# A decoder layer: first transfers reordered, block 1's input statistics on ScalarE, block 0 of h transposed ahead of the parameter rows

## The edit

Block 0 of x is followed at once by item 0 on SyncE's queue, and the parameter rows come behind it. ScalarE's queue now issues block 1 of x, the identity as a transfer of its own, gain and bias, and then the other six planes of constants. ScalarE forms block 1's sum and sum of squared deviations with two accumulating activations, and VectorE's `layer_norm` takes them in place of its own `bn_stats` and `bn_aggr`. TensorE transposes block 0 of h, then the parameter rows, then block 1; ScalarE's evacuations follow the same order. The diff is whole.

```diff
--- before.py
+++ after.py
@@ -133,6 +133,7 @@
         Yl = [r1[:, 2048 * i + 1024:2048 * i + 2048] for i in range(2)]
         inter = r1[:, 4096:4608].rearrange("p (h t) -> p h t", h=NH_R)
         aT = r1[:, 5120:6144].rearrange("p (c t) -> p c t", c=4)
+        ln_scratch = r1[:, 0:D]
         t_region = part(2048)
         dist_bias = t_region.rearrange("p (h s) -> p h s", h=NH_A)
         inner = t_region[:, 0:1024].rearrange("p (h c t) -> p h c t", h=NH_R, c=2)
@@ -217,7 +218,7 @@
 
 
         s_x = [sem("x_block0_loaded"), sem("x_block1_loaded")]; s_gb = [sem("ln_in_gain_loaded"), sem("ln_in_bias_loaded")]; s_par = sem("param_rows_loaded"); s_rp = sem("other_small_params_loaded"); s_rb = sem("bias_rows_loaded")
-        s_con = sem("consts_loaded"); s_lm = sem("level_masks_loaded")
+        s_con = sem("consts_loaded"); s_id = sem("identity_loaded"); s_st = sem("block1_stats_ready"); s_lm = sem("level_masks_loaded")
         s_w = [sem(f"weights_in_slot{i}") for i in range(WSLOTS + 3)]
         s_h = sem("h_ready"); s_hTp = sem("hT_in_psum"); s_hT = [sem("hT_block0_ready"), sem("hT_block1_ready")]
         s_prT = sem("params_in_psum"); s_pr = sem("params_ready")
@@ -360,6 +361,7 @@
         @block.sync
         def _(sp):
             sp.dma_start(h[:, 0, :], x[0, 0:P, :]).then_inc(s_x[0], 16)
+            sp.dma_start(slot(0, KD, N_IDX_COLS)[:, :, NH_I:N_IDX_COLS], stream[0][0]).then_inc(s_w[0], 16)
 
             sp.dma_start(prow[0:32, :], b_in[0, 0:4096].rearrange("(m p) -> m p", p=P)).then_inc(s_par, 16)
             sp.dma_start(prow[32:56, :], b_in[0, COL_GATE:COL_GATE + 3072].rearrange("(m p) -> m p", p=P)).then_inc(s_par, 16)
@@ -389,6 +391,8 @@
                     load_item(i, q, j)
 
             for n, (src, k, w) in enumerate(stream):
+                if n == 0:
+                    continue
                 if n == 1:
                     sp.wait_ge(s_rb, 16 * 4)
                 if n == 16:
@@ -399,10 +403,7 @@
                     load_item(0, 0, 2)
                 if n >= WSLOTS:
                     sp.wait_ge(s_turn, free_at[n - WSLOTS])
-                dst = slot(n, k, w)
-                if n == 0:
-                    dst = dst[:, :, NH_I:N_IDX_COLS]
-                sp.dma_start(dst, src).then_inc(s_w[n % WSLOTS], 16)
+                sp.dma_start(slot(n, k, w), src).then_inc(s_w[n % WSLOTS], 16)
             sp.wait_ge(s_turn, T_OUT)
             load_item(0, 0, 1)
             for q in range(1, 3):
@@ -510,17 +511,23 @@
                 else:
                     nc.scalar.copy(hT[:, 0:4, P:SEQ], banks(4).rearrange("p (k t) -> p k t", k=4)).then_inc(done[1], 1)
 
+            act.dma_start(h[:, 1, :], x[0, P:SEQ, :]).then_inc(s_x[1], 16)
+            act.dma_start(consts[:, 0, :], c_f32[:, 0, :]).then_inc(s_id, 16)
             for i, a in enumerate((ln_in_g, ln_in_b)):
                 act.dma_start(gb[:, i, :], a.rearrange("(a n) -> a n", a=1).to_broadcast((P, D))).then_inc(s_gb[i], 16)
-            act.dma_start(h[:, 1, :], x[0, P:SEQ, :]).then_inc(s_x[1], 16)
-            act.dma_start(consts[:, :, :], c_f32).then_inc(s_con, 16)
-
+            act.dma_start(consts[:, 1:7, :], c_f32[:, 1:7, :]).then_inc(s_con, 16)
+
+            act.wait_ge(s_x[1], 16)
+            link(nc.scalar.activation(ln_scratch, h[:, 1, :], ACT.Copy, accum_out=mv[:, 1, 0:1]))
+            link(nc.scalar.activation(mv[:, 2, 0:1], mv[:, 1, 0:1], ACT.Copy, scale=-1.0 / D))
+            nc.scalar.activation(ln_scratch, h[:, 1, :], ACT.Square, bias=mv[:, 2, 0:1], accum_out=mv[:, 1, 1:2]).then_inc(s_st, 1)
+
+            hT_out(s_hTp, s_hT, 0)
             act.wait_ge(s_prT, 1)
             nc.scalar.copy(params[:, 0:79], banks(6)[:, 0:79]).then_inc(s_pr, 1)
             nc.scalar.copy(dw.rearrange("p c k -> p (c k)"), banks(7)[:, 0:4 * TAPS]).then_inc(s_pr, 1)
             nc.scalar.copy(bdist[0:NH_A, :], banks(6)[0:NH_A, 128:512]).then_inc(s_bd, 1)
-            for b in range(TB):
-                hT_out(s_hTp, s_hT, b)
+            hT_out(s_hTp, s_hT, 1)
             act.wait_ge(s_pr, 2)
 
             act.wait_ge(s_lbv, 1)
@@ -745,17 +752,24 @@
 
             rs = [0]
 
-            def layer_norm(t, i, done, eps=EPS, stats_done=False, gb_ready=None, bias=gb[:, 1, :]):
-
-                if not stats_done:
-                    for half in range(2):
-                        step(V.bn_stats(stats[:, 2 * i + half, :], t[:, half * 512:(half + 1) * 512]))
-                sync()
-                link(V.bn_aggr(mv[:, i, :], stats[:, 2 * i:2 * i + 2, :].rearrange("p a s -> p (a s)")))
-                ask_rsqrt(rstd[:, i:i + 1], mv[:, i, 1:2], eps=eps)
+            def layer_norm(t, i, done, eps=EPS, stats_done=False, gb_ready=None, bias=gb[:, 1, :], by_scalar=False):
+
+                if by_scalar:
+                    dve.wait_ge(s_st, 1)
+                    ask_rsqrt(rstd[:, i:i + 1], mv[:, i, 1:2], scale=1.0 / D, eps=eps)
+                else:
+                    if not stats_done:
+                        for half in range(2):
+                            step(V.bn_stats(stats[:, 2 * i + half, :], t[:, half * 512:(half + 1) * 512]))
+                    sync()
+                    link(V.bn_aggr(mv[:, i, :], stats[:, 2 * i:2 * i + 2, :].rearrange("p a s -> p (a s)")))
+                    ask_rsqrt(rstd[:, i:i + 1], mv[:, i, 1:2], eps=eps)
                 if gb_ready:
                     dve.wait_ge(*gb_ready[0])
-                link(V.scalar_tensor_tensor(t, t, mv[:, i, 0:1], gb[:, 0, :], ALU.subtract, ALU.mult))
+                if by_scalar:
+                    link(V.scalar_tensor_tensor(t, t, mv[:, 2, 0:1], gb[:, 0, :], ALU.add, ALU.mult))
+                else:
+                    link(V.scalar_tensor_tensor(t, t, mv[:, i, 0:1], gb[:, 0, :], ALU.subtract, ALU.mult))
                 dve.wait_ge(s_pout, rs[0])
                 if gb_ready:
                     dve.wait_ge(*gb_ready[1])
@@ -763,7 +777,7 @@
 
             for b in range(TB):
                 dve.wait_ge(s_x[b], 16)
-                layer_norm(h[:, b, :], b, s_h, gb_ready=((s_gb[0], 16), (s_gb[1], 16)))
+                layer_norm(h[:, b, :], b, s_h, gb_ready=((s_gb[0], 16), (s_gb[1], 16)), by_scalar=(b == 1))
             dve.wait_ge(s_h, 2)
             step(V.memset(u_pad[:, :, 0:TAPS - 1], 0.0))
             dve.wait_ge(s_hTp, 2)
@@ -1183,15 +1197,15 @@
                 return ins
 
 
+            pe.wait_ge(s_id, 16)
+            transpose_h(s_h, s_hTp, 0)
             pe.wait_ge(s_par, 16 * 10)
             pe.wait_ge(s_rp, 16 * 4)
-            pe.wait_ge(s_con, 16)
             T.transpose(banks(6)[:, 0:79], prow[0:79, :], consts[0:79, 0, 0:79])
             for c in range(4):
                 T.transpose(banks(7)[:, c * TAPS:(c + 1) * TAPS], dw_rows[0:TAPS, c * P:(c + 1) * P], consts[0:TAPS, 0, 0:TAPS])
             T.matmul(banks(6)[0:NH_A, 128:512], relb[0:NBUCKET, :], buckets[0:NBUCKET, :], start=True, stop=True).then_inc(s_prT, 1)
-            for b in range(TB):
-                transpose_h(s_h, s_hTp, b)
+            transpose_h(s_h, s_hTp, 1)
 
 
             arrived(pe, 0)
```

## The program it belongs to

```python
def layer_norm(x, g, b):
    xf = x.astype(jnp.float32)
    mu = jnp.mean(xf, axis=-1, keepdims=True)
    var = jnp.mean(jnp.square(xf - mu), axis=-1, keepdims=True)
    return ((xf - mu) * lax.rsqrt(var + LN_EPS) * g + b).astype(x.dtype)

h = layer_norm(x, ln_in_g, ln_in_b)              # x: (1, 256, 1024) float32
proj = h @ w_in + b_in                           # w_in: (1024, 7620)
...                                              # split into the inputs of three mixers
y_conv = conformer_conv(conv_in, ...)
y_rnn = hgrn2(r_q, r_f, r_i, r_g, ...)
y_att = dsa_attention(a_q, a_c, i_q, i_k, i_w, ...)
g = jax.nn.sigmoid(gate_in).reshape(Bsz, S, N_BRANCH, D)
merged = g[:, :, 0] * y_conv + g[:, :, 1] * y_rnn + g[:, :, 2] * y_att
h = layer_norm(ALPHA * h + merged @ w_out, ln_mix_g, ln_mix_b)
h = layer_norm(ALPHA * h + moe(h, ...), ln_ffn_g, ln_ffn_b)   # 32 experts, top 4, and a shared one
```

## The kernel as it stood

| | before |
|---|---|
| median time, us (3 runs) | 660.07 |
| lowest to highest, us | 659.91 to 660.46 |
| median, standing for the profiled execution's own time (none was recorded), us | 660.07 |
| its span, us | 658.8 |
| TensorE busy, us (share) | 621.1 (94%) |
| VectorE busy, us (share) | 282.2 (43%) |
| ScalarE busy, us (share) | 150.5 (23%) |
| chain that ended last, TensorE's share | 88% |
| granted TensorE clock from 0 to 600 us | 1.00 |

### Profiler output for the unedited kernel

The page is one execution under the profiler, slowest core; times in us unless marked ns, Lnnn a source line. Parts: engine busy times, 40 slices in busy tenths (PEclk is TensorE's granted clock), DMA queues, the critical chain, the costliest instruction groups (busy, mean ns, idle before and its releaser), DMA issues.

```text
span 658.8 us, 8766 instructions
## 1 busy us (share of the span) xinstructions
PE 621.1 (94%) x3576; PEld 414.7 (63%) x3591; DVE 282.2 (43%) x572; ACT 150.5 (23%) x271; POOL 25.2 (4%) x34
## 2 busy tenths in 40 slices
PE   1999999999999999999998999999999999999982
PEld 0988888766899898888557644444444444444420
DVE  5205999778898714111146212222222222222226
ACT  0311113733212310110013022222222222222220
POOL 4010000000000000100000000000000000000001
PEclk9999999999999999999999999999999999999996
DMA  9993854240300183690783389999999999995201
GB/s 286 387 382 125 293 193 153 104 151 4 124 1 1 68 300 143 223 359 1 276 302 125 128 309 395 393 379 388 379 372 380 379 381 379 384 381 199 65 0 65
DMA packets 64961, 154.17 MB, mean 234 GB/s; under 512 B 1614, under 2 KB 2756, under 8 KB 64932
## 3 DMA queue, kind: packets, MB, share of 16 engines
q1 hardware_dynamic: 62868, 147.11, 60.9%
q0 software_dynamic: 1488, 4.62, 2.0%
q10 hardware_dynamic: 576, 2.03, 1.1%
HBM read 152.69 MB, written 1.06 MB: 233 GB/s over the span
## 4 chain that ended last, share of the span: by engine, by line
PE 88%; DVE 5%; ACT 2%; DMA 2%; issue 1%; POOL 0%; POOLq 0%; ACTq 0%; DVEq 0%
PE ps L1174 33%; PE ps L1466 17%; PE ps L1497 9%; PE ps L1435 7%; PE ps L1446 6%; PE ps L1182 5%; PE ps L1313 2%; DMA consts<-in_c_f 2%; PE ps L1400 2%; PE ps L1511 1%; PE ps L1483 1%; PE ps L1168 1%; PE ps L1286 1%; ACT pool L582 1%; PE ps L1210 1%
## 5 line engine op out<-in xcount | busy, mean ns | idle before, releaser
L1174 PE MATMUL ps<-hT,ring 128*128 128x256 f32 x864 | 192.0, 380 | 0.3 <-DVEq L906 0.3
L1174 PEld LDWEIGHTS ps<-hT,ring 128*128 128x128 f32 x864 | 163.0, 190 | 23.6 <-issue 2.2
L1466 PE MATMUL ps<-ring,pool 128*64 128x512 f32 x320 | 70.4, 592 | 0.0
L1111 DVE SCALAR_TENSOR_TENSOR pool<-ps,small,pool 128x512 f32<-128x512 f32 x32 | 24.0, 751 | 79.7 <-ACT pool L698 79.7
L1466 PEld LDWEIGHTS ps<-ring,pool 128*64 128x64 f32 x320 | 23.4, 137 | 45.2 <-issue 45.2
L1435 PEld LDWEIGHTS ps<-pool 128*128 128x128 bf16 x768 | 42.9, 98 | 13.2 <-issue 13.2
L854 DVE SCALAR_TENSOR_TENSOR pool<-pool 128x256 f32<-128x256 f32 x120 | 47.8, 479 | 0.3
L1435 PE MATMUL ps<-pool 128*128 128x128 bf16 x768 | 45.6, 219 | 0.9 <-issue 0.9
L1174 PE MATMUL ps<-pool,ring 128*128 128x256 f32 x192 | 45.4, 379 | 0.0
L1466 PE MATMUL ps<-pool 128*64 128x512 f32 x192 | 42.3, 593 | 0.0
L1174 PEld LDWEIGHTS ps<-pool,ring 128*128 128x128 f32 x192 | 36.5, 190 | 5.0
(11 more groups left out here) (244 smaller groups left out, 649.5 us busy)
## 6 DMA issues: line engine op xcount, KB each, us to landing
ring<-in_w_expert_gu SPq DMA_DIRECT2D x20, 2048.0 KB, 12.8
ring<-in_w_in SPq DMA_DIRECT2D x14, 2048.0 KB, 13.1
pool<-in_w_expert_gu SPq DMA_DIRECT2D x12, 2048.0 KB, 10.4
ring<-in_w_expert_dn SPq DMA_DIRECT2D x10, 2048.0 KB, 10.7
pool<-in_w_expert_dn SPq DMA_DIRECT2D x6, 2048.0 KB, 10.8
ring<-in_w_out SPq DMA_DIRECT2D x2, 2048.0 KB, 14.3
ring<-in_w_att_proj SPq DMA_DIRECT2D x1, 2048.0 KB, 7.4
ring<-in_w_conv_proj SPq DMA_DIRECT2D x1, 2048.0 KB, 7.8
```

The source lines that it names most:

```text
L1111: V.scalar_tensor_tensor(yo[:, half * 512:(half + 1) * 512], banks(half), slot_g[:, q_:q_ + 1], yo_terms[0][half], ALU.mult, ALU.subtract) ...
L1174: ins = T.matmul(dst, w[:, k, c0:c0 + m], src[:, k, :], start=(k == 0), stop=(k == nk - 1))
L1466: ins = T.matmul(banks(2)[e * CAP:(e + 1) * CAP, :], xT[:, k, e * CAP:(e + 1) * CAP], w[:, k, :], start=(k == 0), stop=(k == KD - 1))
```

## A guess before measuring

TensorE bound the kernel, first waiting for constants, then hardly stopping from the first projection. A projection 1.2 us later plus 0.2 us for identity packets and hand-over took 660.07 us to 661.5 us, range 659.2 to 663.0 us.

## On the chip

New time over old: 1.0062, so slower.

The changed kernel takes 664.22 us (median of 4 runs, 663.88 to 664.80) beside 659.99 us before in the same comparison (659.83 to 660.46). The ratio is 1.0062, 95% interval 1.0047 to 1.0076: slower by 3.1 to 5.0 us.

The account below looks back on a forecast made before the run.

Parts of the forecast that it names:

- What bounds the kernel there: At the start TensorE waits for constants until 14.22 us; moving the first projection's start (20.27 us) moves the end nearly as much.
- The threshold: First projection starts 4.2 us after the parameter rows land, so it is earlier only if they land before 16.0 us.
- The landing of the rows: Parameter rows, last in SyncE's queue behind the first weights, were estimated to land at 17.3 us.
- the forecast start, 21.5 us: First projection on TensorE starting at 21.5 us instead of 20.3 us, costing 1.2 us more.
- the prediction's own sum: Whole kernel: 660.07 us plus 1.4 us, from 1.2 us of later projection and 0.2 us added, gives 661.5 us.
- The later bias row, inside the same wait: Layer norm at the start: the later bias row delays h to about 17 us, within TensorE's wait for the rows.
- The 0.2 us added for the identity's small packets and a later hand-over: Extra cost at the kernel's start for the identity's own transfer and a later hand-over: 0.2 us.
- Reordering shifts bytes between queues and adds no throughput: DMA engines, full between 7 and 14.2 us, finish the same start bytes at 16.5 to 18.0 us.
- The way to the other side: Weights issued 4 us earlier get half the engines, rows land by 14.5 us, projection starts 18.7 us, kernel 658.5 us.

## Afterwards

### Why the prediction was right in its mechanism and wrong in its size

The main cause, shown: the first 1792 KB of weights, issued ahead of the ten small parameter-row transfers in SyncE's queue, held those rows back until 19.0 us, and in TensorE's program the transposes of the rows stand ahead of the first projection. That one move alone, made in the kernel before, took it from 660.09 us to 665.78 us (start of the first projection 25.83 us instead of 20.27 us); with it alone undone, the changed kernel took 659.07 us instead of 664.22 us. The order of gain and bias is not it: with gain and bias put first and the weights left ahead, the time was 665.04 us.

**What bounds the kernel there: right.** The prediction said that whatever moves the start of the first projection moves the end by nearly as much. The start moved by 3.00 us, one run of passes far behind it (at 241.63 us before) by 2.92 us, the span by 3.3 us. The median moved by 4.2 us; about 1 us of that is in no trace. Elsewhere the end followed less closely: with the weights put back behind the rows a start 0.92 us earlier was worth 0.40 us at those passes, and with the weights' move alone a start 5.56 us later cost 4.48 us there.

**The threshold: right.** It said that the projection starts 4.2 us after the rows have landed, and that they must land before 16.0 us for a gain. The weight load for the rows' transposes began at 19.04 us, the moment they were there, and the projection at 23.27 us, 4.2 us later.

**The landing of the rows: the step that failed.** It estimated 17.3 us, from the argument that the same bytes through full engines end at 16.5 to 18.0 us. The measured 19.0 us makes nearly all of the difference between the forecast start, 21.5 us, and the actual one, 23.27 us; put into the prediction's own sum it gives 663.2 us, and the last 1.0 us to the measured 664.22 us stays unplaced. The estimate lay ahead of the weights themselves, behind which the rows stood. These landed between 18.0 and 18.8 us in all eight kernels that were traced, whether issued at 1.2 us or at 5.3 us (18.0 us before, 18.8 us after the change), and rows that stood behind them in the queue came another 0.2 to 1.8 us later.

The engines were not full to the end, either. This is the DMA view of the kernel after, 15.5 to 19.2 us in 40 slices (busy tenths of the 16 engines, then what they moved):

```profile
DMA  9999886452339998643999898999989999999999
GB/s 363 435 360 363 258 294 216 153 197 97 130 116 255 144 205 144 125 144 122 255 299 299 324 299 332 349 459 415 404 329 365 376 399 465 421 399 421 354 399 465
```

From 15.9 to 17.3 us the engines moved 97 to 294 GB/s where the kernel before moved 388 GB/s. SyncE's next strip of weights was issued at 15.60 us, about 1.9 us later than before, since it waits for four small rows on GpSimd's queue, and the last of these was itself held up (10.0 us of wait instead of 8.0 us). That the gap alone put the rows at 19 us is not shown, and a run speaks against it: with gain and bias first and the weights still ahead, the next strip was issued at 14.11 us, the engines stayed full (363 GB/s over the same 15.5 to 19.2 us, against 299 GB/s), and the rows landed at 19.85 us. What fixes the landing of such small transfers behind a large one to better than 2 us stays open; in the three kernels that had them so, they came at 19.0, 19.85 and 19.97 us.

**"The later bias row, inside the same wait": nearly, but by no margin.** It put h at about 17 us. The bias row landed at 15.77 us, block 0 of h was ready at 17.2 us, and its transposes ended at 19.27 us, as late as the rows landed. With the bias row 5.6 us earlier the kernel was no faster, so it is a second, equal hold and not a second loss.

**The 0.2 us added for the identity's small packets and a later hand-over: not there.** The identity landed at 7.3 us, ten microseconds before TensorE used it, and the way from the rows to the projection took the forecast 4.2 us.

**"Reordering shifts bytes between queues and adds no throughput": right.** The weights issued 4.1 us earlier landed 0.8 us later.

**The way to the other side: refuted.** It needed rows at 14.5 us; with the weights ahead of them the rows never came before 16.98 us, not even on the other queue.

That the queue's order matters was shown by moving the ten row transfers to the other queue with the weights still first: they landed at 16.98 us instead of 19.97 us, and the time fell from 665.78 us to 663.40 us. The Trainium skill, "DMA: Bandwidth & Descriptors", section "Queues, rings and completion order", says that an engine consumes each ring's descriptors in order and takes turns between the queue rows that have work. By that rule the rows must wait out the weights in their own queue and only share time with another's, and the two runs agree: 3.0 us less wait, and not none.

What the parts are worth, by the start of the first projection: the weights ahead of the rows cost 3.9 us inside the changed kernel (19.35 to 23.27) and 5.6 us in the kernel before (20.27 to 25.83). Where the rows are late, transposing block 0 of h ahead of them saves 1.6 us: one block's transposes stand behind the rows (1.90 us) in place of two (3.48 us). Without the weights' move the rest of the change gains 0.9 us at that point, and 1.0 us in the median time (ratio 0.9987, 0.9975 to 0.9999, so barely clear of none); with gain and bias put first as well, nothing (660.53 us, ratio 1.0004).

### What to carry to other kernels

Before a large transfer is moved ahead in a queue, list what stands behind it in that queue and which engine cannot go on without it: kilobytes that gate an engine belong in front of megabytes that do not. Another queue helped here only by half: with the weights first, the start of the projection was 5.6 us late with the rows behind them and still 2.7 us late with the rows on the other queue. When the engines are already full, an earlier issue does not bring an earlier landing; it takes the time from everything else under way, and here, with the weights' move alone, the constants on the other queue landed 1.6 us later (15.8 us instead of 14.2 us). Work given to an idle engine pays only where the engine it came from was the one waited for: the statistics took 2.8 us on ScalarE against 1.6 us on VectorE, and helped, by 0.3 us at the start of the projection, only where VectorE was waiting for a transfer.

### What the runs showed of the hardware

An earlier start was not repaid in full. With the weights behind the rows the projection began 0.92 us earlier than in the kernel before (19.35 against 20.27 us), but took 5.21 us instead of 4.68 us and was 0.40 us ahead at one run of passes near 241 us. A later start was not charged in full either: with the weights' move alone the projection began 5.56 us later (25.83 us), took 3.60 us, and was 4.48 us behind at that point. The passes of the first projection, one microsecond at a time (count: minimum, median, maximum ns), in the kernel before at 21 to 22 us and 23 to 24 us:

```profile
L1182 PE MATMUL ps<-ring,hT x6: 427/427/428, 20.7 to 21.8; 128*128 128x132 f32 x6
...
L1182 PE MATMUL ps<-ring,hT x12: 276/276/276, 22.8 to 24.0; 128*128 128x132 f32 x12
```

and with the weights behind the rows, at the same two times:

```profile
L1197 PE MATMUL ps<-ring,hT x6: 427/427/428, 20.7 to 21.8; 128*128 128x132 f32 x6
...
L1197 PE MATMUL ps<-ring,hT x11: 276/276/276, 22.8 to 24.0; 128*128 128x132 f32 x11
```

Identical passes go by at 6 in a microsecond and then at 12. The step comes near 22 us in both kernels, although TensorE's first work began at 14.36 us in one and at 13.45 us in the other; in the changed kernel, with first work at 17.33 us, the slower passes last until about 25 us, and with the weights' move alone (first work at 20.01 us) all passes of the projection go at the higher rate. So the time won at the start was spent on more passes at the lower rate. The granted clock reads 1.00, the 2.4 GHz level, in all these stretches. Here it is in the kernel before (stretch, us, busy of each engine, then granted clock, DMA share, GB/s):

```profile
20.00:22.00 2.00, 2.00 (x11) 2.00 (x10) 1.23 (x5) 1.14 (x3) 0.00 (x0) 1.00 1.05 387
22.00:24.00 2.00, 2.00 (x19) 2.00 (x18) 0.71 (x5) 1.24 (x3) 0.00 (x0) 1.00 1.06 388
```

The column does not show the step that the passes show; their rates have the ratio of the two levels, 1.2 and 2.4 GHz. The Trainium skill, "TensorE: Matmul & The Clock Gate", section "Seeing it yourself", says that the clock's trace events have been observed to be unreliable on this chip; these rows agree with that caution, for a stretch at the start. That the lower rate is the clock was not tested by a run of its own, and the starts compared are of single executions.
